# Reordering VectorE's and ScalarE's steps in a fused attention block

## The edit

In units 8 to 11 of `steps2`, two `ada_add` now stand before `ada_use` instead of behind it, and the second `attend2` of a unit stands behind one `ada_add` and the gain instead of before them. The Fourier copy `fourier_first` stands behind `attend2(9)` and three `ada_add` instead of before them. The first Fourier projection on TensorE waits for the sixth copy of value units instead of the fifth. No work is added or removed.

```diff
             if b == 0:
-                nc.tensor.wait_ge(h2["vput"], 5)
+                nc.tensor.wait_ge(h2["vput"], 6)
...
                 if u != 10:
                     yield "ada_sum", (u + 3) // 2
+                yield "ada_add", 2
                 if u != 10:
                     yield "ada_use", (u + 3) // 2
-                yield "ada_add", 2
                 yield "proj", (u, (1,))
                 yield "tr", u - 1
                 yield "sum", u
+                yield "ada_add", 1
+                yield "gain", u
                 if u > 8:
                     yield from attend2(s + 1)
-                yield "ada_add", 1
-                yield "gain", u
                 yield "ada_add", 2 if u == 8 else 1
...
             yield "fourier_proj", 1
-            yield "fourier_first", 0
             yield from attend2(9)
             yield "ada_add", 3
+            yield "fourier_first", 0
             yield "fourier_chan", 0
```

## The computation

```python
def ada_params(cond, w_ada, b_ada):
    m = jax.nn.silu(cond) @ w_ada + b_ada
    return jnp.split(m[..., None, :], 6, axis=-1)

def diff_attend(q, k, v, lam):
    s = jnp.einsum('bqhmd,bkhmd->bhmqk', q, k).astype(jnp.float32)
    p = jax.nn.softmax(s, axis=-1)
    a = p[:, :, 0] - lam * p[:, :, 1]
    return jnp.einsum('bhqk,bkhe->bqhe', a.astype(v.dtype), v)

def fourier_mix(f):
    b, n = f.shape[0], f.shape[1]
    fg = f.reshape(b, n, N_FOURIER_GROUPS, FOURIER_GROUP_DIM).astype(jnp.float32)
    y = jnp.fft.fft2(fg, axes=(1, 3), norm='ortho').real
    return y.reshape(b, n, FOURIER_W).astype(f.dtype)

def merge_even(att, f, subln, lam_init, w_out):
    b, n = att.shape[0], att.shape[1]
    att = rmsnorm_2(att, subln) * (1.0 - lam_init)
    o = jnp.concatenate([att.reshape(b, n, ATTN_V_W), fourier_mix(f)], axis=-1)
    return o @ w_out
```

## Where the time went without the edit

| | |
|---|---|
| Time, median of 3 runs | 1933.3 us (1932.66 to 1938.77) |
| Profiled execution, its own time | 1938.77 us |
| Its span in the profile | 1936.9 us |
| TensorE (PE) busy | 1455.9 us (75%) |
| VectorE (DVE) busy | 489.7 us (25%) |
| ScalarE (ACT) busy | 239.2 us (12%) |
| GpSimd (POOL) busy | 83.1 us (4%) |
| DMA | 717.52 MB, mean 370 GB/s |
| Attention layer, 740 to 820 us: VectorE busy | 73.77 of 80 us |
| Attention layer, 820 to 860 us: TensorE busy | 38.94 of 40 us |

### One profiled run, no edit

The page is one execution under the profiler, slowest core; times in us unless marked ns, Lnnn a source line. Parts: engine busy times, 40 slices in busy tenths (PEclk is TensorE's granted clock), DMA queues, the critical chain, the costliest instruction groups (busy, mean ns, idle before and its releaser), DMA issues.

```text
span 1936.9 us, 28863 instructions
## 1 busy us (share of the span) xinstructions
PE 1455.9 (75%) x12714; PEld 799.2 (41%) x12714; DVE 489.7 (25%) x970; ACT 239.2 (12%) x584; POOL 83.1 (4%) x92
## 2 busy tenths in 40 slices
PE   9888986677787899998656666567999655656665
PEld 5455542233343354665323223225866322323222
DVE  4774421111112059842001000004543000000001
ACT  3122221111211122321000000001001000000000
POOL 2210000000000023100000000000000000000000
PEclk9998999898799999999878778878999887888877
DMA  9543999999999987568999999999977999999997
GB/s 368 197 173 117 369 415 420 422 421 420 420 418 416 409 323 270 224 280 362 424 419 419 424 419 421 421 419 381 363 291 318 418 423 419 420 423 419 423 420 290
DMA packets 122657, 717.52 MB, mean 370 GB/s; under 512 B 5920, under 2 KB 10528, under 8 KB 97824
## 3 DMA queue, kind: packets, MB, share of 16 engines
q1 hardware_dynamic: 121392, 713.24, 90.5%
q10 hardware_dynamic: 1136, 2.36, 0.3%
HBM read 714.54 MB, written 1.05 MB: 369 GB/s over the span
## 4 chain that ended last, share of the span: by engine, by line
DMA 54%; PE 34%; DVE 6%; issue 2%; POOL 2%; ACT 1%; SPq 1%; ACTq 0%; DVEq 0%; POOLq 0%
DMA ring<-in_moe_w_down 21%; DMA ring<-in_moe_w_up 16%; DMA ring<-in_w_down 9%; PE bank L1661 5%; PE bank L2526 4%; PE bank L504 4%; DMA ring<-in_w_gate 4%; PE bank L1613 3%; PE bank L1604 3%; DMA ring<-in_moe_w_gate 2%; PE bank L338 2%; PE bank L945 2%; PE bank L976 2%; PE bank L648 1%; PE bank L2285 1%
## 5 line engine op out<-in xcount | busy, mean ns | idle before, releaser
L1613 PE MATMUL bank<-ring,arena 128*32 128x256 f32 x3968 | 293.3, 449 | 176.7 <-DMA ring<-in_moe_w_up 116.3
L1661 PE MATMUL bank<-ring,arena 128*32 128x256 f32 x2944 | 244.5, 489 | 173.2 <-DMA ring<-in_moe_w_down 135.6
L1613 PEld LDWEIGHTS bank<-ring,arena 128*32 128x32 f32 x3968 | 144.7, 125 | 304.5 <-issue 114.2
L1661 PEld LDWEIGHTS bank<-ring,arena 128*32 128x32 f32 x2944 | 115.8, 135 | 291.8 <-issue 165.0
L1604 PE MATMUL bank<-ring,arena 128*32 128x512 f32 x1008 | 136.3, 654 | 60.9 <-DMA ring<-in_w_up 31.7
L504 PE MATMUL bank<-ring,low 128*128 128x512 f32 (+1 forms) x352 | 154.9, 591 | 0.6 <-DVE arena L556 0.6
L1733 DVE TENSOR_TENSOR arena<-arena,bank 128x128 f32<-128x128 f32 (+1 forms) x64 | 22.7, 355 | 518.9 <-PE bank L1613 515.3
L1687 PE MATMUL bank<-arena 32*128 32x256 f32 x1024 | 95.4, 443 | 16.7 <-PE bank L1687 10.6
L504 PEld LDWEIGHTS bank<-ring,low 128*128 128x128 f32 x352 | 67.0, 197 | 70.1 <-issue 68.9
L1739 ACT ACTIVATE arena<-bank 128x256 f32<-128x256 f32 x64 | 24.6, 384 | 572.7 <-PE bank L1674 570.0
L1748 DVE TENSOR_TENSOR arena<-bank,gate_strips 128x256 f32<-128x256 f32 x32 | 13.6, 425 | 301.4 <-PE bank L1661 301.4
(11 more groups left out here) (310 smaller groups left out, 1351.5 us busy)
## 6 DMA issues: line engine op xcount, KB each, us to landing
ring<-in_moe_w_gate SPq DMA_DIRECT2D x62, 2048.0 KB, 24.8
ring<-in_moe_w_up SPq DMA_DIRECT2D x62, 2048.0 KB, 26.9
ring<-in_moe_w_down SPq DMA_DIRECT2D x62, 2048.0 KB, 26.9
ring<-in_w_up SPq DMA_DIRECT2D x32, 2048.0 KB, 26.2
ring<-in_w_gate SPq DMA_DIRECT2D x31, 2048.0 KB, 24.9
ring<-in_w_down SPq DMA_DIRECT2D x30, 2048.0 KB, 26.2
ring<-in_ada_w SPq DMA_DIRECT2D x24, 2048.0 KB, 13.1
ring<-in_attn_w_in SPq DMA_DIRECT2D x8, 2048.0 KB, 20.5
```

The source lines that it names most:

```text
L1613: last = nc.tensor.matmul(GU[up][32 * j:32 * j + 32, 0:QW], xgT[:, x + kk, a:a + C], w[:, kq, j * QW:(j + 1) * QW], start=(kk == 0), stop= ...
L1661: last = nc.tensor.matmul(z_bank(M)[32 * j:32 * j + 32, 0:QW], act_s[:, b, q * C:(q + 1) * C], w[:, kq, j * QW:(j + 1) * QW], start=(kk == ...
```

## Forecast, written ahead of the run

VectorE was taken to bound mid-attention, TensorE from about 822 us, then weight DMA from 900 us. Terms of +2 and +2.9 us summed to +4.9, taken as +4 us: 1937.3 us, range 1931.0 to 1943.0.

## Measured

The edit cost 0.65% of the run time.

| | before | after |
|---|---|---|
| Time, median | 1934.18 us (5 runs, 1932.66 to 1938.77) | 1946.52 us (5 runs, 1943.14 to 1949.28) |
| Ratio, 95% interval | | 1.0065 [1.0051, 1.008] |
| Profiled execution, its time and span | 1938.77, 1936.9 us | 1949.03, 1947.2 us |
| TensorE busy | 1455.9 us | 1474.2 us |
| VectorE busy | 489.7 us | 489.3 us |

The kernel is slower by 0.65%, some 12 us, with no work added. VectorE does the same amount and is less busy in the middle of the attention layer; TensorE's busy time grows by 18 us although it runs the same 12714 matmuls, so some of them ran slower.

A forecast was written before the change was run, and what follows sets the result against it.

The forecast's parts named there:

- Step 1: Units 8 to 11: new root waits, the vanished rotation wait, later scores and gate use; +2 us on VectorE's chain by 794 us.
- the unfavourable case: Nothing absorbed; the extra wait before the Fourier projection and 0.8 us at first scores add up: +7.5 us, 1940.8 us; slower 0.33.
- Step 2: End of attention: the Fourier copy ends at 816.90 us, channel matmuls follow, so sequence matmuls start +2.9 us later.
- Step 3: Fourier projection waits for one more value copy: about 1.6 us on TensorE, mostly hidden because VectorE was later still.
- Step 4: Some of the +2 us may be absorbed in the Fourier copy's waits, so +4 us was taken instead of +4.9 us.

## Looking back

### Why the prediction was wrong

It gave 1937.3 us, within 0.3% of before, and a range of 1931.0 to 1943.0 us; the median is 1946.52 us. That the kernel gets slower was right, but both terms of its sum were far too small: 2 us for the reordered steps up to 794 us and 2.9 us for the Fourier copy were foretold, and 7.8 and 5.9 us are in the trace.

**Main cause.** The new order puts the results that TensorE waits for behind other work in VectorE's and ScalarE's in-order queues: the gate use (`ada_use`) behind two accumulation steps, the maxima of the scores behind the gain, the Fourier copy behind an attention step. TensorE waits 3.32, 2.50 and 3.08 us at these places, and behind each wait it runs at half its clock (granted 0.56, 0.50, 0.54). The attention layer, from the gate sum of unit 8 to its last output matmuls, goes from 115.96 to 129.65 us, 13.7 us more, and the weight loads of the mixture behind it wait for that end. The parts alone lengthen this stretch by 6.15 us (gate use behind the two steps), 4.06 us (attention behind the gain) and 5.79 us (the late Fourier copy with the longer wait of the projection). With idle matmuls put into the three waits, the granted clock there is 1.00 and the stretch is 5.4 us shorter: that much, in one pair of traces, was the clock. The 8.3 us that are left are the later releases for the most part; they also hold one more slow stretch, behind a wait that was not filled, and are net of the lateness that earlier waits took up. The prediction priced the reordering on VectorE's queue and took no matmul as slower than before.

**Step 1, the first term of the sum: wrong size.** The prediction took +2 us by 794 us for VectorE's new waits and late scores. Ahead of the Fourier projection, where the Fourier part has no effect yet, TensorE is 7.78 us late. The exchange on VectorE itself was right: the gain waits 1.53 us (1.3 foretold), and the rotation's 1.17 us wait is gone. But the gate use of unit 8, which had no price of its own in the +2 us and 0.8 us on top in the unfavourable case, made the first scores start 5.58 us later. In the kernel before VectorE was never idle there: it took the maximum of the first scores at 752.12 us straight behind the accumulation steps. In the changed one it idles 4.39 us ahead of it (the kernel before, then the changed one):

```profile
752.12 1.28 DVE L2154 TENSOR_REDUCE small<-bank 128x1 f32<-128x512 f32 x2
```

```profile
754.26 1.29 DVE L2154 TENSOR_REDUCE small<-bank 128x1 f32<-128x512 f32 x2 [4.39 <-PE bank L2147]
```

Of the 5.58 us, 2.59 are the later gate use, which reaches TensorE's transposes in full. The other 3.0 us, which had no price at all, are the half rate: the transposes take 1.12 us instead of 0.66 and the projection between them and the scores 6.17 us, at the granted clock of 0.56, instead of 3.60. The waits for the exponentials of two later steps, 2.26 and 2.50 us, add to it.

**Step 2, the Fourier copy: right mechanism, size too small.** The copy follows the step's last copy, and the channel matmuls follow it, as foretold. +2.9 us was taken for the start of the sequence matmuls; alone, with the projection's longer wait, the Fourier part measured 5.79 us, and without that wait 5.60 us. The wait itself was sized well: without the projection's longer wait the channel matmuls start 3.64 us later, where the prediction has 3.8. What is missing lies behind it. The sum took the channel matmuls at the 1.89 us of the trace before; behind their wait they took 3.68 us in the changed kernel, and 2.64 and 3.78 us with the Fourier part alone, with and without the projection's longer wait.

**Step 3, the longer wait of the projection: small in the end, but not for the foretold reason.** The prediction had about 1.6 us on TensorE, mostly hidden because VectorE was later still. TensorE waits 1.53 us. VectorE is not later: in the changed kernel it waits 1.23 us for the scores behind that projection.

```profile
812.32 1.29 DVE L2154 TENSOR_REDUCE small<-bank 128x1 f32<-128x512 f32 x2 [1.23 <-PE bank L2147]
```

With the Fourier copy late and that wait left out, the channel matmuls start 1.39 us earlier, and a longer stretch at half rate takes nearly all of it back: 0.2 us is left at the end of the layer. That this term came out small is luck of the clock in one pair of traces.

**Step 4, absorption: in the wrong place.** The prediction let part of the first term vanish in the waits of the second. None of it did: with the 7.78 us of lateness the Fourier part still added 5.91 us, and alone it adds 5.8 us. What was taken up lies within the first term, in two waits of TensorE in the kernel before: 1.44 us ahead of the modulation sum took up some 1.5 us, and 2.55 us ahead of unit 11's transposes 2.3 us. The prediction named neither.

**The unfavourable case.** It adds 1.6 and 0.8 us to 4.9, which is 7.3 us and not the +7.5 us written; the median is 12.3 us higher.

**Right:** from about 822 us TensorE sets the pace, and the loss at the layer's end goes to the total. From the sequence matmuls on the lateness stays at 13.69 us, and the median is 12.3 us higher, with an interval of 9.9 to 15.5 us.

### What to carry to other kernels

When two engines keep each other busy with little slack, a reordering that is neutral for one engine's queue must also be priced on the other's: list each result that the second engine waits for, how far back in its producer's queue it moves, and which waits the second engine already has that can take up the lateness. Where a new wait on TensorE like those seen here (2.3 to 3.3 us) appears, price the matmuls behind it at the half-rate duration that the trace shows elsewhere as the unfavourable case, not at the duration that they had in the trace before. If the wait can't be avoided, idle matmuls that fill it are worth a try: here they took back 5.4 of 13.7 us.

### What the runs showed that was not expected

The clock did not fall behind every wait. With only the attention steps moved behind the gain, the scores of step 4 waited 2.27 us, and the stretch from 771 us had a granted clock of 0.69; in the changed kernel the same scores waited 2.26 us and the clock stayed at 1.00:

```profile
771.00:776.30 5.30, 5.25 (x24) 0.69 0.00 0
```

```profile
777.00:780.80 3.80, 3.78 (x25) 1.00 0.00 0
```

Why the two differ stays open. With the three other waits filled by idle matmuls the clock fell behind this one too (2.27 us, granted 0.73 from 768 to 774 us).

The kernel before has a slow stretch itself: behind a 2.55 us wait at 792 us the sixteen matmuls of unit 13 took 4.91 us instead of 3.62, at a granted clock of 0.71 from 792 to 797.8 us. The changed kernel reaches that place late, has no wait there, and takes 3.76 us, so the reordering gave back 1.15 us here.
